# Scale and bias rows spread by TensorE products instead of broadcast loads, in an encoder on eight cores

### Which function is being tuned?

```python
def pool_mixer(h, w_pool, b_pool, scale):
    ...
    for gi, w in enumerate(POOL_WINDOWS):          # windows 2, 4, 8, 16; 256 channels each
        ...
        pooled = window_sum / count - hf[:, :, sl]
        y = jnp.einsum('btc,cd->btd', pooled, w_pool[gi].astype(jnp.float32)) + b_pool[gi].astype(jnp.float32)
        outs.append(y)
    y = jnp.concatenate(outs, axis=-1) * scale.astype(jnp.float32)
    return y.astype(h.dtype)

def trunk(...):
    for i in range(DEPTH):                         # 2
        h = rms_norm(x, norm_mix[i])
        if i % N_MIXERS == 0:
            x = x + pool_mixer(h, pool_w[j], pool_b[j], pool_scale[j])
        else:
            x = x + attention_mixer(h, attn_w_qkv[j], attn_q_gain[j], attn_k_gain[j], attn_w_o[j])
        h = rms_norm(x, norm_ffn[i])
        x = x + swiglu_ffn(h, ffn_w_gate_up[i], ffn_w_down[i])
    return x
```

### Which lines change?

The scale and bias rows are loaded as one row each, through ScalarE's queue ahead of its two other loads. TensorE spreads them over the partitions: a column of ones times the row, two f32 products of 512 columns for each row, into banks 4 to 7, after 8 of the 16 warm-up products. VectorE copies the scale out of PSUM and multiplies the bias by the scale as it takes it out. The bias is added to x between the scalings of the band, the two evictions of VectorE stand between the scalings of the pool weights, and the second norm of x stands ahead of the first split of an operand.

```diff
--- before.py
+++ after.py
@@ -199,6 +199,7 @@
         pooled = at("pooled", [P, KC, T], F32, o_op + 32 * K)
         scale_b = at("scale_b", [P, D], F32, o_tmp)
         bias_b = at("bias_b", [P, D], F32, o_tmp + 4 * K)
+        scale_row, bias_row = at("scale_row", [1, D], F32, o_act), at("bias_row", [1, D], F32, o_act + 4 * K)
         h_f = at("h_f", [P, NT, D], F32, o_act + 16 * K)
         s_f = [at(f"s_f{j}", [P, 4, T], F32, o_act + 8 * K * j) for j in range(2)]
         gain_b = at("gain_b", [P, D], F32, o_tmp + 8 * K)
@@ -256,6 +257,7 @@
         ident = at("ident", [P, P], F32, o_misc)
         junk = at("junk", [P, T], BF16, o_misc + 512)
         stat = at("stat", [P, 256], F32, o_misc + 1536)
+        ones = at("ones", [1, P], F32, o_misc + 2560)
         cos_q, sin_q = at("cos_q", [P, HD], F32, o_misc + 2560), at("sin_q", [P, HD], F32, o_misc + 3072)
         assert base + o_misc + 3584 <= nc.sbuf_usable_end
 
@@ -286,8 +288,9 @@
         raw_in, ffn_in = [sem(f"raw_in{i}") for i in range(RAW)], [sem(f"ffn_in{i}") for i in range(FFN_RAW)]
         ident_made, eps_made = sem("ident_made"), sem("eps_made")
         inner_filled, inner_made, junk_made = sem("inner_filled"), sem("inner_made"), sem("junk_made")
-        bias_scaled, block_banded, x_biased = sem("bias_scaled"), sem("block_banded"), sem("x_biased")
+        block_banded, x_biased = sem("block_banded"), sem("x_biased")
         set_loaded = sem("set_loaded")
+        ones_made, rows_spread, rows_taken = sem("ones_made"), sem("rows_spread"), sem("rows_taken")
 
         sq_done, root_done, inv_done, band_done = sem("sq_done"), sem("root_done"), sem("inv_done"), sem("band_done")
         pool_w_scaled, banded = sem("pool_w_scaled"), sem("banded")
@@ -461,12 +464,10 @@
 
             for t in range(NT):
                 sp.dma_start(x[:, t, :], x_in_d[t]).then_inc(x_in[t], 16)
-            sp.dma_start(scale_b[:, :], pool_scale.unsqueeze(0).broadcast_to([P, D])).then_inc(scale_in, 16)
             for i in range(2):
                 pair = slice(2 * i, 2 * i + 2)
                 sp.dma_start(pool_wt[:, pair, :, :], pool_w.rearrange("g (k p) e -> p g k e", p=P)[:, pair]
                              ).then_inc(pool_w_in[i], 16)
-            sp.dma_start(bias_b[:, :], pool_b.unsqueeze(0).broadcast_to([P, D])).then_inc(bias_in, 16)
             load_group(0, 0)
             sp.dma_start(gain_b[:, :], norm_ffn[0].unsqueeze(0).broadcast_to([P, D])).then_inc(gain_in, 16)
             for r in (2, 1, 3):
@@ -554,7 +555,21 @@
 
 
             pe.wait_ge(junk_made, 1)
-            for _ in range(WARM):
+            for _ in range(WARM // 2):
+                pe.matmul(bank[:, 0, :], junk[:, 0:P], junk[:, :], start=True, stop=True)
+
+            def spread(row, b):
+
+                for h in range(2):
+                    pe.matmul(bank[:, b + h, :], ones[:, :], row[:, half(h)], start=True, stop=True
+                              ).then_inc(rows_spread, 1)
+
+            pe.wait_ge(ones_made, 1)
+            pe.wait_ge(scale_in, 16)
+            spread(scale_row, 4)
+            pe.wait_ge(bias_in, 16)
+            spread(bias_row, 6)
+            for _ in range(WARM // 2):
                 pe.matmul(bank[:, 0, :], junk[:, 0:P], junk[:, :], start=True, stop=True)
             pe.wait_ge(ident_made, 2)
 
@@ -562,6 +577,8 @@
             for t in range(NT):
                 pe.wait_ge(band_done, 2 * t + 2)
                 for c in range(KC):
+                    if t == 0 and c == 4:
+                        pe.wait_ge(rows_taken, 4)
                     rows = x[:, t, blk(c)]
                     win = band[:, t, c // 2, :]
                     lo, hi = (REACH if t == 0 else 0), (BAND - REACH if t == NT - 1 else BAND)
@@ -945,6 +962,8 @@
                 n = unit_len(u)
                 nc.scalar.activation(split_tile(u)[0][:, 0:n], source(u)[:, 0:n], ACT.Copy).then_inc(hi_done, 1)
 
+            act.dma_start(scale_row[:, :], pool_scale.unsqueeze(0)).then_inc(scale_in, 16)
+            act.dma_start(bias_row[:, :], pool_b.unsqueeze(0)).then_inc(bias_in, 16)
             act.dma_start(edge[:, :, :, :, :], edge_d).then_inc(edge_in, 16)
             act.dma_start(gain_c, gain_col).then_inc(gain_c_in, 16)
 
@@ -1300,6 +1319,7 @@
                 nc.vector.tensor_tensor(lo, src, hi.bitcast(F32), ALU.subtract).then_inc(done, 1)
 
             nc.vector.memset(junk[:, :], 0.0).then_inc(junk_made, 1)
+            nc.vector.memset(ones[:, :], 1.0).then_inc(ones_made, 1)
             for g, w in enumerate(WINDOWS):
                 nc.vector.memset(inner[:, g, :], 1.0 / w).then_inc(inner_filled, 1)
 
@@ -1342,19 +1362,29 @@
                 dve.wait_ge(banded, c + 1)
                 nc.vector.tensor_copy(pooled[:, c, :], bank[:, c, :]).then_inc(pooled_vec, 1)
 
-            for t in range(NT):
-                scaled_band(t)
-            dve.wait_ge(scale_in, 16)
-            for i in range(8):
+            for h in range(2):
+                dve.wait_ge(rows_spread, h + 1)
+                nc.vector.tensor_copy(scale_b[:, half(h)], bank[:, 4 + h, :]).then_inc(rows_taken, 1)
+            scaled_band(0)
+            dve.wait_ge(rows_taken, 2)
+            for h in range(2):
+                dve.wait_ge(rows_spread, 3 + h)
+                nc.vector.tensor_tensor(bias_b[:, half(h)], bank[:, 6 + h, :], scale_b[:, half(h)], ALU.mult
+                                        ).then_inc(rows_taken, 1)
+            scaled_band(1)
+            scaled_band(2)
+            dve.wait_ge(rows_taken, 4)
+            biased(0)
+            scaled_band(3)
+            biased(1)
+            for i in range(4):
                 scaled_weight(i)
-            dve.wait_ge(bias_in, 16)
-            nc.vector.tensor_tensor(bias_b[:, :], bias_b[:, :], scale_b[:, :], ALU.mult).then_inc(bias_scaled, 1)
-            dve.wait_ge(bias_scaled, 1)
-            biased(0)
             evict(BY_VECTOR[0])
+            for i in range(4, 8):
+                scaled_weight(i)
             evict(BY_VECTOR[1])
-            for t in range(1, NT):
-                biased(t)
+            biased(2)
+            biased(3)
 
             def first_sum(g):
 
@@ -1410,8 +1440,8 @@
             first_norm(0)
             mixed(1)
             mixed(2)
+            first_norm(1)
             operand_lo(0)
-            first_norm(1)
             first_norm(2)
             mixed(3)
             operand_lo(1)
```

### What does the profiler show before the change?

How to read it: one execution, slowest core, us unless ns; L and a number is a source line. 1 busy time by engine, 2 the same in 40 slices (tenths; PEclk the granted TensorE clock), 3 DMA queues, 4 the chain that set the end, 5 groups by cost and what they waited for, 6 DMA issues and landing times.

```text
span 597.0 us, 7950 instructions; the slowest of 8 cores (570.3 to 597.0 us)
## 1 busy us (share of the span) xinstructions
PE 577.5 (97%) x2754; PEld 485.4 (81%) x2754; DVE 389.5 (65%) x402; ACT 273.6 (46%) x320; POOL 82.2 (14%) x46
## 2 busy tenths in 40 slices
PE   7999999999999999999999999999888899899997
PEld 4988888888888888788888889988867787788886
DVE  1786454554562377976625577739778888798885
ACT  3554413422411342634212435446636677777772
POOL 2002060300006304400041221004000200000000
PEclk8788888888888999999999999999989899999999
DMA  8950510352420080082510310756445589999960
GB/s 195 298 194 1 172 40 1 90 193 70 142 70 2 0 271 13 1 281 71 160 52 1 106 37 17 238 165 225 142 141 171 183 233 319 319 310 325 324 249 35
DMA packets 41926, 87.41 MB, mean 146 GB/s; under 512 B 1696, under 2 KB 7072, under 8 KB 41888
## 3 DMA queue, kind: packets, MB, share of 16 engines
q1 hardware_dynamic: 41600, 86.64, 45.0%
q10 hardware_dynamic: 288, 0.27, 0.2%
HBM read 86.38 MB, written 0.52 MB: 146 GB/s over the span
## 4 chain that ended last, share of the span: by engine, by line
PE 82%; DVE 6%; issue 5%; ACT 3%; DMA 3%; SPq 0%; DVEq 0%; ACTq 0%
PE bank L545 72%; PE bank L552 3%; PE bank L595 3%; PE bank L569 2%; DVE w_lo L1296 2%; DMA raw<-w_qkv 2%; DMA x<-x 1%; ACT w_hi L946 1%; PE bank L813 1%; DVE kv_lo L1296 0%; ACT junk L1103 0%; ACT ht_hi L1052 0%; DVE x L1490 0%; DVE ht_lo L1300 0%; PE bank L572 0%
## 5 line engine op out<-in xcount | busy, mean ns | idle before, releaser
L1296 DVE TENSOR_TENSOR w_lo<-raw,w_hi 128x2048 fp32r<-128x2048 f32 (+1 forms) x59 | 134.6, 2285 | 71.0 <-ACT w_hi L946 70.9
L946 ACT ACTIVATE w_hi<-raw 128x2048 fp32r<-128x2048 f32 (+1 forms) x60 | 108.6, 1816 | 87.1 <-PE bank L545 81.9
L545 PE MATMUL bank<-w_hi,op_hi 128*128 128x512 f32 (+1 forms) x344 | 134.5, 391 | 1.0 <-DVE w_lo L1296 1.0
L545 PE MATMUL bank<-w_hi,op_lo 128*128 128x512 f32 (+1 forms) x344 | 133.2, 387 | 0.0
L545 PE MATMUL bank<-w_lo,op_hi 128*128 128x512 f32 (+1 forms) x344 | 133.2, 387 | 0.0
L545 PEld LDWEIGHTS bank<-w_hi,op_hi 128*128 128x128 f32 x344 | 68.6, 199 | 12.6 <-issue 1.2
L545 PEld LDWEIGHTS bank<-w_hi,op_lo 128*128 128x128 f32 x344 | 68.5, 199 | 11.9
L545 PEld LDWEIGHTS bank<-w_lo,op_hi 128*128 128x128 f32 x344 | 68.6, 199 | 11.2
L545 PE MATMUL bank<-w_hi,act_hi 128*128 128x512 f32 x176 | 71.7, 408 | 0.4 <-DVE w_lo L1296 0.4
L545 PE MATMUL bank<-w_hi,act_lo 128*128 128x512 f32 x176 | 71.0, 404 | 0.0
L545 PE MATMUL bank<-w_lo,act_hi 128*128 128x512 f32 x176 | 71.0, 403 | 0.0
(11 more groups left out here) (201 smaller groups left out, 844.9 us busy)
## 6 DMA issues: line engine op xcount, KB each, us to landing
raw<-w_gu SPq DMA_DIRECT2D x28, 1024.0 KB, 7.3
raw<-w_down SPq DMA_DIRECT2D x14, 1024.0 KB, 7.6
in_op<-w_gu SPq DMA_DIRECT2D x12, 1024.0 KB, 15.2
raw<-w_qkv SPq DMA_DIRECT2D x6, 1024.0 KB, 5.4
in_op<-w_down SPq DMA_DIRECT2D x6, 1024.0 KB, 18.4
raw<-w_o SPq DMA_DIRECT2D x4, 1024.0 KB, 4.8
x<-x SPq DMA_DIRECT2D x4, 512.0 KB, 10.3
raw<-w_gu SPq DMA_DIRECT2D x4, 512.0 KB, 4.1
```

What stands on the lines that cost most here:

```text
L545: ins = pe.matmul(out, a[i], w[j], start=bool(start and n == 0), stop=bool(stop and n == 2), skip_group_check=True)
L946: nc.scalar.activation(split_tile(u)[0][:, 0:n], source(u)[:, 0:n], ACT.Copy).then_inc(hi_done, 1)
L1296: nc.vector.tensor_tensor(lo[:, 0:n], source(u)[:, 0:n], hi[:, 0:n].bitcast(F32), ALU.subtract).then_inc(lo_done, 1)
```

### What were the times without the change?

| | |
|---|---|
| time, median of 3 runs | 600.6 us (596.77 to 645.45) |
| profiled execution, its own time | 598.56 us |
| its span on the slowest core (core 3) | 597.0 us |
| spans of the eight cores | 570.3, 574.7, 591.0, 597.0, 570.5, 577.5, 576.6, 576.8 us |
| mean granted clock of the eight cores | 0.994, 0.985, 0.946, 0.936, 1.000, 0.988, 0.991, 0.988 |
| busy on core 3 | TensorE 97%, VectorE 65%, ScalarE 46%, GpSimd 14% |
| broadcast of the scale row, issue to landing, core 3 | 512 KB, 13.9 us |
| broadcast of the bias row, issue to landing, core 3 | 512 KB, 17.8 us |

### Did it help?

The kernel now needs 3.1% less time.

The changed kernel took 578.82 us (median of 4 executions, 578.46 to 632.09), the kernel before 599.26 us (median of 4, 596.77 to 645.45); the ratio is 0.9688, 95% interval 0.966 to 0.9716. The medians hold every execution, and the ratio leaves the disturbed ones (632.09 and 645.45 us) out. By these numbers the change made the kernel 3% faster. The rest of this document shows that the 3% come from the granted clocks that the two kernels happened to get, and that the change itself is worth next to nothing, if anything a loss of 1 to 2 us.

A forecast was written before the change was run, and what follows sets the result against it. TensorE, busy 97% of the span, was taken to bound the program. Losses of 1.7 to 1.9 us against the 2.56 us stall and some tenths gave 1 us gained to 2 lost: 599 us, 8 in 10 between 592 and 606.

The forecast's parts named there:

- the level to which the sum was added: Whole program: 599 us, 8 times in 10 between 592 and 606, though granted clocks move the cores from 570 to 597 us.
- The exchange at the start: Before the first channel-mixer product: later band products against a saved pool-product stall, 1 us gained to 2 us lost over cores.
- The four products that spread the rows: Between the warm-up products: four f32 products of 512 columns, about 0.9 us each, about 3.5 us together.
- The 16 warm-up products: Program start, from 1.87 us: 5.45 us on core 4, 6.55 us on core 3, there all at the slower pace.
- the first band product: After warm-up and spread: near 10.9 against 9.01 us on core 4, 12.2 against 10.55 on core 3; losses 1.9 and 1.7.
- The way to the slower side: Spread products at half pace (7 us), slow warm-up behind, band products about 5 us later, end near 604 us; over 2% slower: 3%.
- TensorE's stop for VectorE's eviction: In the pool product: 2.56 us on core 4 goes as the first eviction moves between the scalings; core 3 has none.
- some tenths: Norm ahead of the split: a gain of some tenths of a us, besides the stall that goes.

### Why was the prediction wrong?

The prediction was 599 us, between 592 and 606, with no change as the likeliest outcome; measured were 578.8 us and a ratio of 0.9688.

**The main cause of the measured 3% is the granted clock that the kernel before got in its session.** Its profile had two cores at a granted clock of 0.81 from 33.5 to 194 us, which ended at 591 and 597 us beside six cores at 570 to 577 us; after the change no core had such a stretch, and all ended at 570 to 577 us. The stretch is no property of the old kernel: run again without any edit, the kernel before took 577.1 us (23 executions) where the changed kernel took 578.7 us, ratio 1.0012 with an interval of 0.9993 to 1.0031. The medians lie 1.6 us apart, to the changed kernel's loss, which that interval does not tell from nothing. Nor does the change prevent it: in another session the changed kernel had two cores at 0.81 from 31 to 190 us and took 597.5 us, with the kernel before at 597.0 us.

**The step that failed was the level to which the sum was added.** The reasoning set the loss and the gain of the first 40 us against each other and put the balance on 599 us, as if that were what the program takes. It noted that granted clocks move the cores by far more, from 570 to 597 us, and then gave a range of 7 us to either side, which holds no execution in which all cores keep their clock. The profile before had the second level in it: six cores below 578 us. The range had to reach down to it.

**The exchange at the start was read right in kind, and its terms were mis-sized.**
- The four products that spread the rows were forecast at 3.5 us together. They took 7.4 us on five of eight cores of a profile with no core at 0.81 (3.77 + 3.61) and 4.0 to 4.4 us on the other three. On the five they ran at half pace (that of 1.2 GHz) at a granted clock of 1.00 in the rows. The forecast took the pace of late products for early ones.
- The 16 warm-up products were forecast to take as long as before, 5.45 us on one core and 6.55 us on the other, of which the prediction said "all at the slower pace"; that would have been over 7 us. Cut in two by the spreading products they took 6.9 to 7.2 us in all on every core of the same profile (3.57 + 3.59 us, 0.45 us each). The forecast had no term for this.
- Together the first band product came 5.1 us later in the mean, where 1.7 to 1.9 us were forecast. The way to the slower side that the prediction named (four products in about 7 us and a slow warm-up behind) did come about in its first half.
- Its second half, an end 5 us later, did not. Of the 5.1 us, 1.4 us came back in the band products, which in the kernel before ran at a mean granted clock of 0.77 from 10.25 to 25 us on four of the eight cores, and 2.3 us between the pool product's start and the first gate product, where TensorE of the kernel before stood 1.5 us in the mean of the cores and that of the changed kernel nowhere.
- TensorE's stop for VectorE's eviction, early in the pool product, went on all the cores that had had one, as forecast. With such a stop of 2.7 us put back, the first gate product came 2.9 us later behind the pool product's start (18.05 against 15.13 us, both at a granted clock of 1.00). The time was 603.46 us against 600.53 us for a kernel with the same products with VectorE's old order and no stop; that it reaches the end whole fits these times and is not shown by them alone, as their intervals overlap.
- The balance of 1.4 us later at the first gate product, and 1.6 us in the time, lies inside the forecast of 1 us gained to 2 us lost. That is luck in part: the loss was 5.1 us where 1.9 were forecast at most, the gain 3.7 us where 2.6 and some tenths were, and in two other pairs of profiles the changed kernel was ahead at that point, by 0.4 and 1.6 us on the cores without a stretch at 0.81. Had both kernels been measured at the same clocks, "no change" would have been the outcome.

The first rivals for the 3%, that TensorE's stops bring the clock down and the change removes them, also fell. The changed kernel had its stretch at 0.81 on two cores on which TensorE, once it had begun, stopped neither ahead of it nor in it, and the kernel before, with its stops, ran without such a stretch in 34 of 35 executions of one session. A kernel with no stop at all up to 46 us, with spread rows and VectorE's old order, took 600.5 us beside 600.3 us of the kernel before; in that session all cores of both were at 0.92 to 0.96, one execution of 622.12 us apart.

What stays open: what puts a pair of cores at 0.81, and why one session has it in most executions, one in almost none, and one holds all cores at 0.92 to 0.96. Only one execution of the kernel before was profiled in the first session, so that its other ones (597.93 and 600.6 us) had such a stretch is argued from their times alone. Nor is it shown why the changed kernel was spared there: three of its four executions had all cores at 0.98 to 1.00, and the fourth (632.09 us) had four cores at 0.86 to 0.91. And whether the change shifts the odds a little can't be said: where both levels occurred, the changed kernel was near 578 us in 2 of 6 and 11 of 13 executions, the kernel before in 3 of 12 and 34 of 35.

### What carries over to other kernels?

Before a forecast is put on a measured level, look at the spans and clocks of all cores: if the core that sets the time has a long stretch at a lower granted clock and its neighbours don't, the program has a second level, here 20 us away, and no edit is needed to reach it. A gain as large as the gap between the two levels is to be measured against the kernel before in a session where both are seen undisturbed; the number to trust here was a ratio of 1.0012, not 0.9688. Work added to an early, slow-paced stretch of TensorE is priced by rows of that stretch: here it cost twice the late rows' price on five of eight cores.

### What did the runs show of the hardware?

- A granted clock of 0.81 comes to cores in pairs (2 and 3, 0 and 1, 0 to 3), starts near 31 to 35 us, ends near 190 to 195 us, and costs about 20 us of time. The Trainium skill, "TensorE: Matmul & The Clock Gate", under "Seeing it yourself", tells of a limiter of the current that takes a whole die to 13/16 of the clock once three of its cores run dense matmuls. The level agrees (13/16 is 0.8125, the rows have 0.81), the extent doesn't: in the profile before, cores 0 and 1 of the same die stayed at 1.00 while 2 and 3 were at 0.81, and in the session in which the kernel before took 577.1 us eight busy cores ran from 42 us on at 0.99 to 1.00 in the profiles of both kernels. The measurement decides.
- Chips, or sessions, differ: the same kernel took 600.3 us with all cores at 0.92 to 0.96, and 577.1 us with all at 0.985 to 1.00 in every execution but one (635.67 us).
- Early in the program a granted clock of 1.00 in the rows doesn't mean full pace. Eight products of zeros took 3.59 us at a granted clock of 1.00, 0.45 us each, behind products of a single row of weights. In the kernel before 16 of them took 5.45 us on core 4, all at 1.00: half of them the first 3.57 us, the other half the 1.88 us behind. On a core of the changed kernel on which the four single-row products ran at full pace (2.07 + 1.91 us), the eight products of zeros behind them ran at a granted clock of 0.51. That the single row of weights brings the low pace is not shown; no run varied it alone.
